# Bias vectors by additions, five banks for the input projection, the last output tile in halves, and another first load

**Trace summary.** How to read it: one execution, slowest core, us unless ns; L and a number is a source line. 1 busy time by engine, 2 the same in 40 slices (tenths; PEclk the granted TensorE clock), 3 DMA queues, 4 the chain that set the end, 5 groups by cost and what they waited for, 6 DMA issues and landing times.

```text
span 1110.4 us, 15697 instructions
## 1 busy us (share of the span) xinstructions
PE 1105.1 (100%) x5232; PEld 941.8 (85%) x5232; DVE 592.1 (53%) x1070; ACT 500.1 (45%) x808; POOL 462.1 (42%) x221
## 2 busy tenths in 40 slices
PE   9999999999999999999999999999999999999998
PEld 7788888888888888889999999888888888888887
DVE  6785775445454521125688888878645454540000
ACT  5333444444444423233777778644543444442120
POOL 4454534444435354443223233244544435344442
PEclk9999999999999999999999999999999999999999
DMA  8232322323232233333222333132323232224331
GB/s 270 77 115 86 123 76 95 113 77 112 88 101 85 64 105 104 92 94 119 76 77 76 101 100 96 49 103 87 132 76 113 87 102 94 78 68 115 90 110 69
DMA packets 47125, 108.19 MB, mean 97 GB/s; under 512 B 4272, under 2 KB 19632, under 8 KB 47088
## 3 DMA queue, kind: packets, MB, share of 16 engines
q1 hardware_dynamic: 44752, 103.46, 29.5%
q10 hardware_dynamic: 2336, 4.24, 1.4%
HBM read 105.54 MB, written 2.15 MB: 97 GB/s over the span
## 4 chain that ended last, share of the span: by engine, by line
PE 97%; DVE 2%; ACT 0%; DMA 0%; issue 0%; SPq 0%; ACTq 0%; DVEq 0%
PE bank L1219 17%; PE bank L1221 17%; PE bank L1220 17%; PE spt L1219 8%; PE spt L1220 8%; PE spt L1221 8%; PE bank L1404 4%; PE bank L1406 4%; PE bank L1405 4%; PE obank L1507 2%; PE spt L1489 1%; PE spt L1478 1%; PE spt L1479 1%; PE bank L1464 1%; PE bank L1286 1%; PE bank L1289 0%
## 5 line engine op out<-in xcount | busy, mean ns | idle before, releaser
L456 POOL TENSOR_TENSOR wl<-raw,wh 128x1024 fp32r<-128x1024 f32 (+2 forms) x214 | 457.9, 2144 | 623.1 <-ACT wh L491 622.8
L1219 PE MATMUL bank<-xh,wh 128*128 128x512 f32 x800 | 311.3, 389 | 0.0
L1220 PE MATMUL bank<-xl,wh 128*128 128x512 f32 x800 | 311.2, 389 | 0.0
L1221 PE MATMUL bank<-xh,wl 128*128 128x512 f32 x800 | 311.2, 389 | 0.0
L491 ACT ACTIVATE wh<-raw 128x1024 fp32r<-128x1024 f32 (+2 forms) x214 | 201.8, 946 | 157.2 <-PE spt L1221 138.3
L1219 PEld LDWEIGHTS bank<-xh,wh 128*128 128x128 f32 x800 | 150.2, 188 | 32.1 <-issue 0.9
L998 DVE TENSOR_TENSOR work<-bank,rstd 128x512 f32<-128x512 f32 x88 | 60.6, 691 | 217.8 <-PE bank L1221 217.7
L1220 PEld LDWEIGHTS bank<-xl,wh 128*128 128x128 f32 x800 | 150.2, 188 | 31.2
L1221 PEld LDWEIGHTS bank<-xh,wl 128*128 128x128 f32 x800 | 150.2, 188 | 31.1
L1219 PE MATMUL spt<-bh,wh 128*128 128x512 f32 x408 | 158.8, 389 | 0.0
L1220 PE MATMUL spt<-bl,wh 128*128 128x512 f32 x408 | 158.7, 389 | 0.0
(11 more groups left out here) (167 smaller groups left out, 1205.8 us busy)
## 6 DMA issues: line engine op xcount, KB each, us to landing
raw<-w_up SPq DMA_DIRECT2D x88, 512.0 KB, 3.3
raw<-w_down SPq DMA_DIRECT2D x32, 384.0 KB, 3.1
raw<-w_qkv SPq DMA_DIRECT2D x32, 384.0 KB, 3.3
raw<-w_down SPq DMA_DIRECT2D x32, 320.0 KB, 2.9
raw<-w_in SPq DMA_DIRECT2D x14, 512.0 KB, 3.7
raw<-w_out SPq DMA_DIRECT2D x8, 512.0 KB, 3.3
work<-bias_rows ACTq DMA_DIRECT2D x16, 256.0 KB, 4.0
raw<-w_o SPq DMA_DIRECT2D x8, 512.0 KB, 3.6
```

The costliest lines, as they stand in the source:

```text
L456: nc.gpsimd.tensor_tensor(wl[s][:, 0:n], raw[s][:, 0:n], plain(wh[s][:, 0:n]), ALU.subtract).then_inc(s_lo, 1)
L1219: mm(dst, wh[s][:, w], hi, start=first, stop=False)
L1220: mm(dst, wh[s][:, w], lo, start=False, stop=False)
L1221: return mm(dst, wl[s][:, w], hi, start=False, stop=last)
```

**Timings so far.**

| what | before |
|---|---|
| time, median of 3 runs (lowest, highest) | 1112.2 us (1111.82, 1112.36) |
| the profiled execution: time, span | 1112.48 us, 1110.4 us |
| TensorE busy over the span | 1105.1 us (100%), 5232 matmuls |
| VectorE, ScalarE, GpSimd busy | 592.1, 500.1, 462.1 us |
| TensorE in the stretch 31 to 84 us | 53.00 us busy, 235 matmuls, granted clock 1.00 |
| first product matmul, start of the last one | 6.32 us, 1106.73 us (modelled 0.39 long) |
| waits of TensorE that the trace lists | 0.9 us for the first memset, 0.8 us for the first rounded weights |
| share of the chain of waits | TensorE 97%, VectorE 2% |

**Reference program.**

```python
def conv_pool_mixer(xn, w_in, conv_w, pool_w, pool_scale, w_out):
    proj = xn @ w_in                                   # [512, 1024] @ [1024, 2048]
    h, gate_b, gate_c, pin = jnp.split(proj, [512, 1024, 1536], axis=-1)
    ya = gate_b * causal_dwconv3(gate_c * h, conv_w)
    p32 = pin.reshape(B, S, 4, 128)
    pooled = jnp.stack([causal_window_mean(p32[:, :, g], k)
                        for g, k in enumerate((2, 4, 8, 16))], axis=2) - p32
    yb = jnp.einsum('bsgc,gcd->bsgd', pooled, pool_w).reshape(B, S, 512) * pool_scale
    return jnp.concatenate([ya, yb], axis=-1) @ w_out

# in layer 1's attention (scores s = q k^T * 64**-0.5 + bias):
bias = rel_table[t5_causal_bucket(dist)]               # 32 buckets, 16 heads

# trunk
x = x + conv_pool_mixer(rmsnorm(x, even_norm), ...)
x = x + conv_glu_ffn(rmsnorm(x, ffn_norm[0]), ...)
x = x + dilated_attention(rmsnorm(x, odd_norm), ...)
x = x + conv_glu_ffn(rmsnorm(x, ffn_norm[1]), ...)
```

**Patch.** The bias vectors are made by VectorE alone: the first 16 distances are added one to one from the transposed table, the others by one addition for each run of distances in the same bucket; the matmul, the one-hot load and its wait are gone. The loads for it go out later, and the work moves to the down projection of layer 0. The input projection uses obank as a fifth bank, first for unit 4; the norm's two pieces on TensorE move later by one product group and by two k steps of unit 4. ScalarE rounds units 5 to 8 at other points of its first group, and it waits for all xl before it rounds unit 4. The first 25 KB of the parameters are loaded from ScalarE's queue, and SyncE's queue begins with x. The last tile is added and stored in two halves of 256 columns.

```diff
+def bucket_runs():
+
+    runs = []
+    for dist in range(BUCKETS // 2, SEQ):
+        bucket = relative_bucket(dist)
+        if runs and runs[-1][0] == bucket:
+            runs[-1][2] = dist + 1
+        else:
+            runs.append([bucket, dist, dist + 1])
+    return runs
+
+
+RUNS = bucket_runs()
+
...
-    onehot = np.zeros((BUCKETS, SEQ), np.float32)
+    onehot = np.zeros((1, 1), np.float32)
     count = np.full((2 * PAIRS, NVEC), MASKED, np.float32)
...
         if n:
-            onehot[relative_bucket(dist), dist] = 1.0
             count[:, y] = math.log(n)
...
-        oh_sb, rel_sb = tiles([sum(front), SEQ, 2 * PAIRS])[1:]
         bv_sb = sb("bv_sb", [P, NVEC])
+        rel_t = sb("rel_t", [P, BUCKETS])
...
         out_bank = [rbank[0], rbank[1], bank[2][:], bank[3][:]] * 2
+        in_bank = [b[:] for b in bank] + [obank[:]]
         wo_bank = [b[:] for b in bank] + [rbank[0], rbank[1], nbank, obank[:]]
...
         s_setup = sem("s_setup")
-        s_bvmm = sem("s_bvmm")
         s_bv = sem("s_bv")
...
         s_store = sem("s_store")
+        s_last = [sem("s_last_left"), sem("s_last_right")]
+
+        sides = [slice(0, SEQ // 2), slice(SEQ // 2, SEQ)]
...
-            sp.dma_start(par[:, 0:C_FFN], params[:, 0:C_FFN]).then_inc(s_par, 16)
             for u in range(2):
...
             sp.dma_start(par[:, C_FFN:], params[:, C_FFN:]).then_inc(s_par_b, 16)
-            for dst, src in ((oh_sb[0:BUCKETS, :], onehot), (bv_sb[0:2 * PAIRS, :], count),
-                             (rel_sb[0:BUCKETS, :], rel)):
-                sp.dma_start(dst, src).then_inc(s_setup, 16)
             sp.dma_start(poolraw, poolw).then_inc(s_pool, 16)
...
             residual_loads(U_OUT, w_out)
+            sp.dma_start(bv_sb[0:2 * PAIRS, :], count).then_inc(s_setup, 16)
+            sp.dma_start(rel_t[0:2 * PAIRS, :], rel.rearrange("b h -> h b"),
+                         allow_slow_non_contiguous=True).then_inc(s_setup, 16)
             ffn_loads(0, U_UP0, U_DOWN0)
...
             ffn_loads(1, U_UP1, U_DOWN1)
-            for n in range(KT):
+            for n in range(KT - 1):
                 sp.wait_ge(s_x, 3 * KT + n + 1)
                 sp.dma_start(out[n], x[:, n, :]).then_inc(s_store, 16)
-            sp.wait_ge(s_store, 16 * KT)
+            for n, side in enumerate(sides):
+                sp.wait_ge(s_last[n], 1)
+                sp.dma_start(out[KT - 1][:, side], x[:, KT - 1, side]).then_inc(s_store, 16)
+            sp.wait_ge(s_store, 16 * (KT + 1))
...
+            act.dma_start(par[:, 0:C_FFN], params[:, 0:C_FFN]).then_inc(s_par, 16)
             act.wait_ge(s_small, 1)
...
                 square_first(k)
+            act.wait_ge(s_xl, KT)
             ahead(U_IN, 0, 1)
...
                 if g == 0:
+                    ahead(U_IN, 0, 2)
                     keep_rstd(1)
-                else:
+                    ahead(U_IN, 0, 3)
+                elif g > 1:
                     ahead(U_IN, g, 0)
...
                                      scale=col(C_CONVA + TAPS * g + 2)).then_inc(s_cv, 1)
-                ahead(U_IN, g, 2)
+                if g:
+                    ahead(U_IN, g, 2)
+                else:
+                    ahead(U_IN, 1, 0)
                 act.wait_ge(s_ya, g + 1)
                 nc.scalar.activation(bh[:, MIX + g, :], ya, ACT.Copy).then_inc(s_yah, 1)
-                ahead(U_IN, g, 3)
+                if g:
+                    ahead(U_IN, g, 3)
+                else:
+                    ahead(U_IN, 1, 1)
                 act.wait_ge(s_pd, g + 1)
                 nc.scalar.activation(bh[:, POOLED + g, :], pooled, ACT.Copy).then_inc(s_pdh, 1)
-                if g == 1:
-                    act.wait_ge(s_bv, 1)
-                    act.dma_start(bias_rows, bv_sb[0:2 * PAIRS, :]).then_inc(s_rows, 16)
             for g in range(GROUPS):
                 act.wait_ge(s_yb, g + 1)
-                nc.scalar.activation(bh[:, MIX + GROUPS + g, :], bank[g][:], ACT.Copy,
+                nc.scalar.activation(bh[:, MIX + GROUPS + g, :], in_bank[(4 * GROUPS - 4 + g) % len(in_bank)], ACT.Copy,
                                      scale=col(C_PSCALE + g)).then_inc(s_ybh, 1)
...
                     ahead(down, 0, s, DOWN)
+                if layer == 0:
+                    act.wait_ge(s_bv, len(RUNS) + 1)
+                    act.dma_start(bias_rows, bv_sb[0:2 * PAIRS, :]).then_inc(s_rows, 16)
                 with act.Fori(1, KT - 1) as n:
...
             link(nc.vector.memset(zc[:, 0:2], 0.0))
-            for buf in (pin, pa):
+            for buf in (pin, pa, pb):
                 link(nc.vector.memset(buf[:, 0:PAD], 0.0))
...
             def bias_vectors():
-                dve.wait_ge(s_setup, 48)
-                dve.wait_ge(s_bvmm, 1)
-                open_part = bv_sb[0:2 * PAIRS, P - 1:P - 1 + SEQ]
-                nc.vector.tensor_tensor(open_part, obank[0:2 * PAIRS, :], open_part, ALU.add).then_inc(s_bv, 1)
-                dve.wait_ge(s_bv, 1)
-                link(nc.vector.memset(pb[:, 0:PAD], 0.0))
+
+                dve.wait_ge(s_setup, 32)
+                heads = slice(0, 2 * PAIRS)
+                near = bv_sb[heads, P - 1:P - 1 + BUCKETS // 2]
+                nc.vector.tensor_tensor(near, near, rel_t[heads, 0:BUCKETS // 2], ALU.add).then_inc(s_bv, 1)
+                for bucket, at, end in RUNS:
+                    far = bv_sb[heads, P - 1 + at:P - 1 + end]
+                    nc.vector.tensor_scalar(far, far, rel_t[heads, bucket:bucket + 1], None, ALU.add).then_inc(s_bv, 1)
...
                         dve.wait_ge(s_unit, U_IN + 4 * g + j + 1)
-                    return nc.vector.tensor_tensor(dst, bank[j][:], rstd[:], ALU.mult)
+                    return nc.vector.tensor_tensor(dst, in_bank[(4 * g + j) % len(in_bank)], rstd[:], ALU.mult)
...
                 if g == 0:
-                    bias_vectors()
                     rest_pool_weights()
...
                 dve.wait_ge(s_ybh, g + 1)
-                nc.vector.scalar_tensor_tensor(bl[:, MIX + GROUPS + g, :], bank[g][:], col(C_PSCALE + g),
+                nc.vector.scalar_tensor_tensor(bl[:, MIX + GROUPS + g, :], in_bank[(4 * GROUPS - 4 + g) % len(in_bank)], col(C_PSCALE + g),
                                                plain(bh[:, MIX + GROUPS + g, :]),
...
                     start_norm(2)
+                    bias_vectors()
                     add_residual(0, down + 4, rbank[0])
...
                 else:
-                    with dve.Fori(0, KT // 2) as i:
+                    with dve.Fori(0, KT // 2 - 1) as i:
                         for j in range(2):
                             add_residual(i * 2 + j, i * 8 + (down + 4 * j + 4), rbank[j])
+                    add_residual(KT - 2, UNITS - 4, rbank[0])
+                    dve.wait_ge(s_unit, UNITS)
+                    for n, side in enumerate(sides):
+                        nc.vector.tensor_tensor(x[:, KT - 1, side], rbank[1][:, side], x[:, KT - 1, side],
+                                                ALU.add).then_inc(s_last[n], 1)
...
             first_end(0)
+            first_end(1)
             pe.wait_ge(s_par_b, 16)
             norm_stats(0)
-            first_end(1)
             first_end(2)
-            norm_spread(0)
             first_end(3)
-            pe.wait_ge(s_setup, 48)
-            mm(obank[0:2 * PAIRS, :], rel_sb[0:BUCKETS, :], oh_sb[0:BUCKETS, :],
-               start=True, stop=True).then_inc(s_bvmm, 1)
-            with pe.Fori(1, GROUPS) as i:
-                for j in range(4):
-                    pe.wait_ge(s_inev, i * 4 + (j - 3))
-                    project(bank[j][:], i * 4 + (U_IN + j), j)
-
-
-            pe.wait_ge(s_bv, 1)
+            unit_ready(U_IN + 4)
+            for k in range(KT):
+                if k == 2:
+                    norm_spread(0)
+                last = product(obank[:], 0, k, xh[:, k, :], xl[:, k, :], k == 0, k == KT - 1)
+            last.then_inc(s_unit, 1)
+            for n in range(5, 4 * GROUPS):
+                pe.wait_ge(s_inev, n - len(in_bank) + 1)
+                project(in_bank[n % len(in_bank)], U_IN + n, n % RING)
+
...
                 pe.wait_ge(s_inev, 4 * GROUPS - 3 + g)
+                pool_bank = in_bank[(4 * GROUPS - 4 + g) % len(in_bank)]
                 w = slice(g * P, (g + 1) * P)
                 moving = (bh[:, POOLED + g, :], bl[:, POOLED + g, :])
-                mm(bank[g][:], bh[:, POOLW, w], moving[0], start=True, stop=False)
-                mm(bank[g][:], bh[:, POOLW, w], moving[1], start=False, stop=False)
-                mm(bank[g][:], bl[:, POOLW, w], moving[0], start=False, stop=True).then_inc(s_yb, 1)
+                mm(pool_bank, bh[:, POOLW, w], moving[0], start=True, stop=False)
+                mm(pool_bank, bh[:, POOLW, w], moving[1], start=False, stop=False)
+                mm(pool_bank, bl[:, POOLW, w], moving[0], start=False, stop=True).then_inc(s_yb, 1)
             for g in range(GROUPS):
```

**Forecast.** TensorE was taken to bound the kernel nearly everywhere, so only shortening the head, a few pauses or the tail counts. The terms sum to 2.0 us: 1112.2 - 2.0 = 1110.2 us, range 1109.3 to 1111.3 us.

**Outcome.** The edit hardly moved the run time (-0.2%).

| what | before | after |
|---|---|---|
| time, median of 13 runs (lowest, highest) | 1112.36 us (1111.82, 1113.19) | 1110.29 us (1109.86, 1110.51) |
| ratio, 95% interval | | 0.998 [0.9973, 0.9987] |
| the profiled execution: time, span | 1112.48, 1110.4 us | 1110.32, 1108.5 us |
| TensorE busy | 1105.1 us | 1103.2 us |
| first product matmul | 6.32 us | 6.07 us |

A forecast was written before the change was run, and what follows sets the result against it.

The forecast's parts named there:

- The bias matmul, 1.05 us: Before unit 4: its two passes held TensorE for 1.03 us; removing them and the gap before saves 1.05 us.
- A fifth bank as such saves nothing, since no matmul waited for a bank.: Input projection, unit 4 on obank: the extra bank by itself was claimed to save no time.
- The norm, 0.2 us: Statistics on TensorE: some 0.2 us of waiting after the last sum of squares, removed by the later place.
- The head, 0.45 us: Start of SyncE's queue: without the parameters' issue every load moves up 0.46 us, so the first product gains 0.45 us.
- The tail, 0.3 us: Last tile's addition and store: with halves the second issue starts about as before with half the bytes, saving 0.3 us.
- The risk named, the transposed table load in SyncE's queue: 512 pieces of 4 bytes ahead of layer 0's up weights could stall TensorE some 3 us, giving about 1113.5 us.

**Why the prediction was right, and where it was not.**

The prediction was 1110.2 us, within 1109.3 to 1111.3 us; measured were 1110.29 us. The main cause of the 2.07 us is that the bias matmul left TensorE's program and no wait took its place: from the end of the product ahead of it to unit 4's first it was 1.06 us before and nothing after, and the matmul behind it is 0.10 us quicker. That is read from the two timelines; no run put the matmul back into the finished kernel. It needed the other edits to come out. With the additions alone, on the kernel before, nothing was gained (1113.44 us against 1112.7 us).

- **The bias matmul, 1.05 us.** In the finished kernel 1.16 us; the size held. The prediction took it as a term by itself, and that failed: put in alone, the same removal gave nothing, as its loads, gone from the head of SyncE's queue, let GpSimd start unit 4 at 20.32 us in place of 21.70 us, within VectorE's last xl (2.58 us in place of 0.74), and the statistics started 0.84 us later after the first product. With ScalarE's wait for all xl added, the kernel took 1111.67 us against 1112.27 us.
- **"A fifth bank as such saves nothing, since no matmul waited for a bank."** This step failed. No matmul waited because the bias matmul stood just ahead of unit 4 and covered the wait. Without it and with four banks, unit 4 waited 0.28 us for the first read, and the next matmul was 0.10 us late. In the kernel after there is no such wait. No run took the fifth bank out of the finished kernel, but it must be worth far more there: VectorE's first read of a bank starts at 31.52 us, as the norm now comes later, and unit 4 starts at 28.89 us, so in one of the four banks it would have started at least 2.63 us later (an estimate from these two starts). The two edits belong together.
- **Unit 5's low part.** The prediction didn't look at it. With the additions, ScalarE's wait for all xl and its old order of rounding, unit 5 waited 0.24 us. The change rounds it earlier, and the wait is gone.
- **The norm, 0.2 us.** The wait ahead of the statistics went, 0.21 us, and the statistics were 0.08 us shorter; the size held, by luck twice over. The prediction set the 0.45 us of idle time ahead of the weight load against the 0.23 us from start to start; by starts the loads stand 0.64 us apart (23.67 to 24.31 us), and only the matmuls' 0.44 us (23.90 to 24.34 us) gives 0.21 us. And it wasn't the later place that removed the wait: with the norm's pieces at their old places there was none either, as the last sum now ended in time, 0.56 and 0.27 us ahead of them in two traces. With the norm's pieces at their old places and unit 5 rounded later the kernel took 1110.04 us against 1112.27 us, with no wait at all. With the old places and the new, early rounding of unit 5 it took 1111.81 us against 1112.7 us, as one step of the root was held to 2.00 us and TensorE waited 1.39 us. That risk of the early rounding the prediction didn't name. The new place covers it; the same step took 0.77 us in the kernel after, and nobody waited.
- **The head, 0.45 us.** Mis-sized. The queue's 0.46 us of issue became 0.25 us at the first product in the trace, and ScalarE waited for the parameters until 4.88 us. That their packets, now beside x and the weights, cost the rest is not shown. With the load put back on SyncE's queue the kernel took 1110.43 us, no slower against its own runs of before than the kernel after against its own, and 0.14 us slower median against median. Anything between 0 and 0.25 us fits.
- **The tail, 0.3 us.** Slightly over-sized: 0.22 us from the last matmul's start to the end of the span (3.67 and 3.45 us). The traces with the halves have 3.45 to 3.51 us and the three with a whole last tile 3.67 to 3.71 us, so this small term is a steady one.
- **The risk named, the transposed table load in SyncE's queue.** It landed 4.4 us after its issue, and the trace lists no wait of TensorE after the first product. The additions took 6.3 us of VectorE's time around 390 us, where it had time to spare. The prediction's price for it had no row behind it, and 1110.2 us and 3 us make 1113.2 us, not 1113.5 us.
- **Time outside the span.** No term had it. A run's time less its span fell from 2.02 us in the median before (1.93 us in a second batch) to 1.80 us after, and it was already 1.79 us with the additions alone, so 0.1 to 0.2 us go with the bias matmul, its one-hot input and its loads. Which of them brings it, no run shows.

The terms' errors nearly cancelled: the head fell short by 0.2 us or more and the tail by 0.1 us, while the middle gave 0.2 us more and 0.1 to 0.2 us came from outside the span. The total was better than the account of it.

**What to carry to other kernels.**

When one engine is busy all the time, a piece taken out of its program moves everything behind it against its suppliers: look at the slack of each of them (bank, weights, statistics) over that stretch, not only for waits that the old trace lists, as the piece may have covered them. A load removed from a queue moves other engines' work too, and where GpSimd's work then falls can cost more than the load did. Where two edits are made for one gain, time each alone: here one alone gave nothing, and another, the norm's new place, could be replaced by moving one line.

**What the runs showed of the hardware.**

GpSimd held VectorE, at both sizes of VectorE's operation seen here. While GpSimd's subtraction on 1024 columns ran, an xl that began inside it took 2.58 us in place of 0.74 us, and a step on 4 columns 2.00 us in place of 0.17 us; they ended 0.54 and 0.03 us after GpSimd's. Operations that read one operand from PSUM were not held in these stretches. Where VectorE had begun first (two operations from 36.25 to 37.79 us in the kernel after), GpSimd's subtraction, begun at 37.24 us, took 2.81 us in place of 2.39 us. The kernel after shows an operation that wasn't held and one that was, one behind the other, while GpSimd runs from 22.42 to 27.16 us:

```profile
26.22 0.16 DVE L879 TENSOR_SCALAR small<-spt 128x4 f32<-128x4 f32 x1 [2.76 <-PE spt L1272]
26.42 0.77 DVE L849 TENSOR_SCALAR guess<-small 128x4 int32<-128x4 int32 x1
27.22 0.17 DVE L850 TENSOR_SCALAR small<-small 128x4 f32<-128x4 f32 x1
```

The first reads spt, in PSUM, and takes 0.16 us; the second reads SBUF alone and ends at 27.19 us. The sum at 22.77 us, which reads spt and an SBUF tile, took its usual 0.69 us within the same stretch.

The Trainium skill, in "SBUF — State Buffer", section "Who interferes with whom", says that a VectorE instruction with two SBUF inputs contends with a GpSimd instruction that reads SBUF, that one in a perf mode with two ports contends with GpSimd as well, and that whichever is issued first has the shared pair for its whole length while the other blocks. The rows of operations on two SBUF tiles agree in both orders, though the held xl ended 0.54 us after GpSimd's operation and not its own 0.74 us. The step on 4 columns reads one SBUF tile, so it agrees if it ran in such a mode, which the trace doesn't tell.

The first weights' landing varied by more than the head's edit: with the parameters first on SyncE's queue the first product started at 6.32, 6.67, 6.77 and 7.26 us in four traces, with them on ScalarE's at 5.67, 5.75 and 6.07 us. The 7.26 and the 6.67 us belong to executions 1.0 and 1.7 us over their kernels' medians. A single trace is no measure for a few tenths there.
